# Summing the adaptive-norm modulation on VectorE beside the projections instead of on TensorE in attention

**Profiler page.** The page is one execution under the profiler, slowest core; times in us unless marked ns, Lnnn a source line. Parts: engine busy times, 40 slices in busy tenths (PEclk is TensorE's granted clock), DMA queues, the critical chain, the costliest instruction groups (busy, mean ns, idle before and its releaser), DMA issues.

```text
span 3276.9 us, 52054 instructions
## 1 busy us (share of the span) xinstructions
PE 3190.6 (97%) x21958; PEld 2795.1 (85%) x21958; DVE 1643.4 (50%) x2604; ACT 1353.4 (41%) x2149; POOL 179.3 (5%) x283
## 2 busy tenths in 40 slices
PE   6999999989999999999999999999999999999998
PEld 2788888864568799887579999999999999999998
DVE  2322233457662354445775765565555655555454
ACT  3422233344442354334554444444444444444443
POOL 3000000011001001000211000000000000000000
PEclk9999999999999999999999999999999999999999
DMA  9633222237753446332534555555555555555554
GB/s 376 233 119 122 90 97 90 82 125 275 272 196 110 160 149 206 131 126 102 187 117 164 179 187 186 181 188 197 195 193 187 173 193 194 194 194 193 196 193 158
DMA packets 153257, 566.08 MB, mean 173 GB/s; under 512 B 17568, under 2 KB 17696, under 8 KB 151488
## 3 DMA queue, kind: packets, MB, share of 16 engines
q1 hardware_dynamic: 146160, 529.52, 46.8%
q0 software_dynamic: 6864, 33.23, 2.9%
HBM read 550.10 MB, written 12.58 MB: 172 GB/s over the span
## 4 chain that ended last, share of the span: by engine, by line
PE 93%; DVE 3%; DMA 2%; ACT 1%; POOL 1%; issue 1%; SPq 0%; DVEq 0%; POOLq 0%; ACTq 0%
PE ps L804 20%; PE ps L806 20%; PE ps L805 20%; PE ps L793 7%; PE ps L795 7%; PE ps L794 7%; PE ps L714 2%; PE ps L925 2%; PE ps L888 1%; PE ps L911 1%; DMA sb_raw<-in_stream 1%; PE ps L904 1%; PE ps L879 1%; PE ps L721 1%; POOL sb_scr L1804 1%
## 5 line engine op out<-in xcount | busy, mean ns | idle before, releaser
L1363 DVE TENSOR_TENSOR sb_wlo<-sb_raw,sb_whi 128x1024 fp32r<-128x1024 f32 (+1 forms) x808 | 984.2, 1219 | 1265.7 <-ACT sb_whi L997 1264.5
L997 ACT ACTIVATE sb_whi<-sb_raw 128x1024 fp32r<-128x1024 f32 x812 | 853.8, 1053 | 1066.7 <-PE ps L806 841.4
L804 PE MATMUL ps<-sb_hn_hi,sb_whi 128*128 128x256 f32 (+4 forms) x2944 | 821.7, 279 | 4.7 <-DVE sb_hn_lo L1435 4.1
L805 PE MATMUL ps<-sb_hn_lo,sb_whi 128*128 128x256 f32 (+4 forms) x2944 | 820.5, 279 | 0.0
L806 PE MATMUL ps<-sb_hn_hi,sb_wlo 128*128 128x256 f32 (+4 forms) x2944 | 820.0, 279 | 0.0
L804 PEld LDWEIGHTS ps<-sb_hn_hi,sb_whi 128*128 128x128 f32 x2944 | 555.2, 189 | 5.6 <-DVE sb_hn_lo L1435 4.5
L806 PEld LDWEIGHTS ps<-sb_hn_hi,sb_wlo 128*128 128x128 f32 x2944 | 555.4, 189 | 0.0
L805 PEld LDWEIGHTS ps<-sb_hn_lo,sb_whi 128*128 128x128 f32 x2944 | 554.5, 188 | 0.0
L795 PE MATMUL ps<-sb_whi,sb_lo 128*128 128x512 f32 (+1 forms) x968 | 375.3, 388 | 0.0
L793 PE MATMUL ps<-sb_whi,sb_hi 128*128 128x512 f32 x896 | 354.3, 395 | 0.8 <-DVE sb_lo L1415 0.8
L794 PE MATMUL ps<-sb_wlo,sb_hi 128*128 128x512 f32 x896 | 349.2, 390 | 0.0
(11 more groups left out here) (271 smaller groups left out, 3989.6 us busy)
## 6 DMA issues: line engine op xcount, KB each, us to landing
sb_raw<-in_stream SPq DMA_DIRECT2D x896, 512.0 KB, 3.5
sb_T<-in_stream SPq DMA_DIRECT2D x47, 512.0 KB, 9.6
sb_lo_f<-in_stream SPq DMA_DIRECT2D x33, 512.0 KB, 6.1
sb_wlo_f<-in_stream SPq DMA_DIRECT2D x16, 512.0 KB, 5.9
sb_raw<-in_stream SPq DMA_DIRECT2D x18, 384.0 KB, 2.9
sb_T<-in_x POOLq DMA_DIRECT2D x1, 4096.0 KB, 17.9
z_scratch<-sb_scr POOLq DMA_DIRECT2D x16, 256.0 KB, 2.6
sb_zb<-z_scratch POOLq DMA_DIRECT2D x16, 256.0 KB, 2.9
```

The costliest lines, as they stand in the source:

```text
L804: PE.matmul(o, whi[:, s, w], xh, start=k == 0, stop=False)
L805: PE.matmul(o, whi[:, s, w], xl, start=False, stop=False)
L997: AC.activation(whi[:, s, 0:width], raw_of(n)[:, 0:width], ACT.Copy).then_inc(*hi.up((g.id, c)))
L1363: VE.tensor_tensor(wlo[:, s, 0:width], raw_of(n)[:, 0:width], whi[:, s, 0:width].bitcast(F32), ALU.subtract).then_inc(*lo.up((g.id, c)))
```

**Timings so far.**

| | before |
|---|---|
| median of 3 runs | 3280.22 us (3276.41 to 3283.01) |
| span of the profiled execution | 3276.9 us (fastest of the runs 3276.41 us) |
| TensorE busy | 3190.6 us, 97% |
| VectorE busy | 1643.4 us, 50% |
| ScalarE busy | 1353.4 us, 41% |
| GpSimd busy | 179.3 us, 5% |
| mean TensorE clock granted | 0.989 of full |
| HBM traffic | 172 GB/s over the span |
| TensorE share of the chain that ended last | 93% |

**Reference program.**

```python
sc, scc = silu(c), silu(c_ctx)                         # (1, 2048), (2048,)
for l in range(2):
    shift, scale, gate = split(sc @ w_ada[l] + b_ada[l], 3)        # w_ada[l]: 2048 x 6144
    shift_c, scale_c, gate_c = split(scc @ w_ada[l] + b_ada[l], 3)
    h = rms(x, norm_w[l]) * (1 + scale) + shift
    hc = rms(xc, norm_w[l]) * (1 + scale_c) + shift_c
    # projections of h and hc by w_in[l], w_qb[l], w_kvb[l]; three kinds of attention; gate by silu(z)
    x = x + gate * (merged @ w_out[l])
    if l == 0:
        xc = xc + gate_c * (merged_c @ w_out[l])
# then the second block: pooling, convolution, gates, FFN, on the latent tokens
```

**Patch.** Groups 8 to 19 and 21 to 23 leave attention. Beside the projections, VectorE multiplies each half of a modulation chunk by the condition's value of each row and adds it to a running sum of 128x512, one per condition (one only for the last three groups, which are gates of layer 1). Groups 8 to 16 go beside the projections of layer 0, 17 to 19 beside its output projection, 21 to 23 beside the first projections of layer 1. When a group's 8 chunks are in the sum, TensorE folds the 128 rows with one-column products by a column of ones, into a bank of the projection group that comes next, and VectorE adds the bias from there before that group's own product opens the bank. The extra raw buffers of attention are gone. Groups 0 to 7 and 20 stay as they were.

```diff
@@ -35,13 +35,14 @@
 CH = 1024
 RAW = 4
 RAW_OPEN = 8
-RAW_ATT = 3
 RING = 3
 LEAD = 2
 ADA_FIRST = 8
 ADA_ORDER = [0, 4, 1, 5, 2, 6, 3, 7] + list(range(8, 24))
 ADA_BETWEEN = 20
-ADA_PACE = ([4, 2, 2, 0] * 12, [2, 2, 2, 2, 0, 0] * 3)
+MOD_FIRST = list(range(8, 17))
+MOD_SEAM = [17, 18, 19]
+MOD_LAST = [21, 22, 23]
 BIAS_STEPS = ((6, 14), (2, 6))
 
 B_ORDER = [h for g in (0, 6) for a in range(g, g + 3) for h in (a, a + 3)]
...
@@ -308,6 +310,27 @@
         for p in self.pending:
             self.add("evac", *p)
         self.pending = []
+
+    def mod_queue(self, groups):
+        self.mods = [(g, c) for g in groups for c in range(8)]
+        self.whole = []
+
+    def mod(self, n=1):
+
+        for _ in range(n):
+            if self.mods:
+                g, c = self.mods.pop(0)
+                self.add("mod", g, c, len(self.loads))
+                self.loads.append(("mod", g, c))
+                if c == 7:
+                    self.whole.append(g)
+
+    def fold(self, after, tile):
+
+        if self.whole:
+            g = self.whole.pop(0)
+            self.add("fold", g, after, tile)
+            after.fold = g, tile
 
     def ada(self, g, c):
         self.add("ada", g, c, len(self.loads))
...
@@ -352,35 +375,39 @@
     pl.add("scale", 0, 3)
     for k in range(12, DT):
         pl.add("make", opening[0], k)
+    pl.mod_queue(MOD_FIRST)
     for _ in chunks:
-        pass
-    nada, full = [ADA_FIRST * 8], []
-
-    def ada_turn():
-        if full:
-            pl.add("ada_turn", full.pop())
-
-    def ada_some(n):
-        for _ in range(n):
-            g, c = divmod(nada[0], 8)
-            pl.ada(g, c)
-            nada[0] += 1
-            if c == 7 and g != ADA_BETWEEN:
-                pl.add("ada_row", g)
-                full.append(g)
+        g, c = pl.last_chunk
+        if g is opening[0]:
+            continue
+        pl.mod()
+        if c == g.nch - 1 and g is not opening[-1]:
+            after = opening[opening.index(g) + 1]
+            if after.kind != "kpe":
+                pl.fold(after, 3)
+    assert not pl.mods and not pl.whole
 
     for l, (first, second, third) in enumerate(layers):
         if l:
             pl.add("layer", l)
-            ada_some(4)
+            for c in range(4, 8):
+                pl.ada(ADA_BETWEEN, c)
             pl.add("scale", l, None)
+            pl.mod_queue(MOD_LAST)
             chunks = pl.chunks(first)
             next(chunks)
             pl.add("ada_row", ADA_BETWEEN)
             next(chunks)
             pl.add("ada_turn", ADA_BETWEEN)
             for _ in chunks:
-                pass
+                g, c = pl.last_chunk
+                if g.id > first[1].id and (c % 2 or g.kind in ("kvb", "ka")):
+                    pl.mod()
+                if c == g.nch - 1 and g is not first[-1]:
+                    after = first[first.index(g) + 1]
+                    if after.kind != "kpe":
+                        pl.fold(after, min(3, after.n // P - 1) if after.kind in X_KINDS else 3)
+            assert not pl.mods and not pl.whole
         pl.add("rq", l)
         pl.gemm(second)
         pl.flush()
...
@@ -388,29 +415,33 @@
         pl.left[l] = pl.owner
         pl.turn, pl.owner = 0, {0: None, 4: None}
         slots = slots_of(l)
-        att_from = len(pl.loads)
         for s in range(len(slots)):
             pl.add("score", l, slots, s)
-            ada_turn()
-            if s < len(ADA_PACE[l]):
-                ada_some(ADA_PACE[l][s])
             pl.add("att", l, slots, s)
             if s >= len(slots) - 3:
                 pl.add("make", third[0], s - len(slots) + 3)
-        more = (RAW + RAW_OPEN) + RAW_ATT * l
-        pl.more.append((att_from, len(pl.loads), list(range(more, more + RAW_ATT))))
         chunks = pl.chunks(third, 3)
         for s in range(len(slots), len(slots) + 4):
             pl.add("att", l, slots, s)
             next(chunks)
         pl.add("attended", l, slots)
+        if l == 0:
+            pl.mod_queue(MOD_SEAM)
         for _ in chunks:
-            pass
+            g, c = pl.last_chunk
+            if l == 0:
+                pl.mod()
+                if c == g.nch - 1 and g is not third[-1]:
+                    pl.fold(third[third.index(g) + 1], 3)
         if l == 0:
+            between = iter(range(4))
+            pl.fold(layers[1][0][0], 2)
             for n, p in zip((2, 1, 1, 0), pl.pending):
                 pl.add("evac", *p)
-                ada_some(n)
+                for _ in range(n):
+                    pl.ada(ADA_BETWEEN, next(between))
             pl.pending = []
+            assert not pl.mods and not pl.whole
         pl.flush()
     pl.add("tail")
     pl.gemm(mix)
...
@@ -618,14 +644,18 @@
             return T[:, T_QA:T_QA + 4, 256:512] if h else T[:, T_QB:T_QB + 4, 256:512]
         return PT0[:, h, :, :]
 
-    def arow_of(g):
-        return SC[:, 11, :] if g < ADA_FIRST or g == ADA_BETWEEN else HF[:, 15, :]
-
-    ada_opens = {8: 0, 21: 1}
-    keys_last = [next(g for g in pl.groups if g.kind == "wkvb" and g.layer == l and g.index == 2) for l in range(DEPTH)]
+    arow = SC[:, 11, :]
 
     def ada_bank(g):
-        return 6 + g % 2 if g < ADA_FIRST else 4 if g == ADA_BETWEEN else 7
+        return 6 + g % 2 if g < ADA_FIRST else 4
+
+    def sums_of(g, t):
+
+        i = 2 * (g % 2) + t
+        return SC[:, 8 + i, :] if g in MOD_SEAM else T[:, T_VA + i, :]
+
+    def streams_of(g):
+        return 1 if g in MOD_LAST else 2
 
     drains = {"z": "a", "kpe": "a", "ckv": "av", "cq0": "av", "cq1": "av", "kvb": "av", "qb": "av", "ka": "av",
               "qa": "av", "va": "a", "wqb": "av", "wkvb": "av", "wout": "v", "u": "a", "gc": "a", "ya": "v", "v": "v",
...
@@ -680,12 +710,12 @@
                 was = pl.loads[pl.before[n]]
                 if was[0] == "ada":
                     SP.wait_ge(*ada_used.at(was[1], was[2]))
+                elif was[0] == "mod":
+                    SP.wait_ge(*v_ev.at("mod", was[1], was[2]))
                 else:
                     SP.wait_ge(*lo.at(was[0].id, was[1]))
-            elif h >= (RAW + RAW_OPEN):
-                SP.wait_ge(*used.at("done", keys_last[(h - (RAW + RAW_OPEN)) // RAW_ATT].id))
             width = CH
-            if what[0] != "ada":
+            if what[0] not in ("ada", "mod"):
                 g, c = what
                 width = min(g.kpc, g.kt - c * g.kpc) * g.width
             SP.dma_start(raw_of(n)[:, 0:width], d["stream"][n][:, 0:width]).then_inc(*raw_in[h].up(n))
...
@@ -718,8 +746,20 @@
         def ada_turn(g):
             PE.wait_ge(*a_ev.at("arow", g))
             for m in range(4):
-                mm = PE.matmul(PS[:, ada_bank(g), 2 * m:2 * m + 2], arow_of(g)[:, m * P:(m + 1) * P], C("sum4"),
+                mm = PE.matmul(PS[:, ada_bank(g), 2 * m:2 * m + 2], arow[:, m * P:(m + 1) * P], C("sum4"),
                                start=True, stop=True)
+            mm.then_inc(*e_ev.up(("ada", g)))
+
+        def fold(g, after, tile):
+
+            PE.wait_ge(*v_ev.at("mod", g, 7))
+            if after.before is not None:
+                banks_left(after.before)
+            n = streams_of(g)
+            for m in range(4):
+                for t in range(n):
+                    mm = PE.matmul(PS[:, after.base + tile, n * m + t:n * m + t + 1], sums_of(g, t)[:, m * P:(m + 1) * P],
+                                   C("one"), start=True, stop=True)
             mm.then_inc(*e_ev.up(("ada", g)))
 
         def mean(tag, buf, first, last, *keys):
...
@@ -769,6 +809,11 @@
                 PE.wait_ge(*v_ev.at("rstd", "x"))
             if g.before is layer_last[0]:
                 PE.wait_ge(*v_ev.at("ada", ADA_BETWEEN))
+
+        def folded(g, k, t):
+
+            if k == 0 and g.fold is not None and t == g.fold[1]:
+                PE.wait_ge(*v_ev.at("ada", g.fold[0]))
 
         def chunk(g, c):
             m = g.m0 + c
...
@@ -788,6 +833,7 @@
                 if g.kind in X_KINDS:
                     wh, wl = whi[:, s, w0:w0 + g.width], wlo[:, s, w0:w0 + g.width]
                     for t in range(g.n // P):
+                        folded(g, k, t)
                         o = PS[:, g.base + t, 0:g.width]
                         xt = slice(P * t, P * t + P)
                         PE.matmul(o, xh[:, xt], wh, start=k == 0, stop=False)
...
@@ -1000,7 +1048,7 @@
             AC.wait_ge(*ada_used.at(g, 7))
             if g:
                 AC.wait_ge(*e_ev.at("ada", g - 1))
-            AC.activation(arow_of(g), PS[:, ada_bank(g), :], ACT.Copy).then_inc(*a_ev.up(("arow", g)))
+            AC.activation(arow, PS[:, ada_bank(g), :], ACT.Copy).then_inc(*a_ev.up(("arow", g)))
 
         def square(tag, k):
             acc, bufs, n, _, npool = squares_of(tag)
...
@@ -1057,6 +1105,8 @@
             elif g.kind == "kpe":
                 kpe(g, p)
             elif g.kind == "va":
+                if p == 0:
```

(58 more changed lines are left out.)

**Predicted.** The prediction took TensorE to bound the projections and, nearly full, attention of layer 0, where VectorE takes over after the change. It summed 3280 - 55 (attention) + 27 (folds) + 8 (lateness) = 3260 us, range 3236 to 3290.

**Effect.** Faster: a run takes 1.0% less time than it did.

The kernel after took 3251.95 us (median of 4 runs, 3248.15 to 3254.57) against 3279.51 us before, a ratio of 0.9898 with a 95% interval of 0.9858 to 0.9937: the medians differ by 28 us and the interval allows 21 to 47. That is 8 us under the predicted time. The profiled execution spans 3249.7 us, at a mean granted clock of 0.986.

The account below looks back on a forecast made before the run.

Parts of the forecast that it names:

- Attention was paced by TensorE, and the modulation was on its path: Attention of layer 0: TensorE nearly full, 93.5 of 100 us, 24 of these modulation products; VectorE has 70 of 100.
- A wait of 8.7 us for the first modulation load: Where attention opens: one wait of 8.7 us for a modulation load, counted among what the change removes.
- VectorE becomes the limit at 84% of attention: Attention of layer 0: VectorE's about 155 us of work at 84% busy needs some 185 us instead of 220.
- Layer 1: Attention of layer 1: 10 us off, as VectorE is already close to its limit there.
- Folds, forecast 27 us: Added on TensorE: 12 folds of 16 short records and 3 of 8, 1.85 us per 16, all on the path.
- VectorE beside the projections, busy for 5.0 of 5.3 us per chunk: Projections: four multiply-adds, 3.0 us, join VectorE's 2.0 us per chunk and fit beside 5.3 us of matmuls.
- 8 us of lateness: Projections: VectorE's evacuations and splits run late at times; 8 us allowed.
- The strongest case for slower: Projections: some 46 busy chunks each 0.9 us longer, 41 us instead of 8, 3293 us; slower by over 0.2%: 0.20.

**Why the prediction came out, and which steps missed.**

The kernel became 28 us faster, from 3280 to 3252 us, because TensorE was nearly full in attention and 57 us of its work left there: in attention of layer 0 it was busy for 225.2 of 234.7 us before and for 167.9 of 184.8 us after. That stage shrank by 50 us and attention of layer 1 by 6, while TensorE took on 25 us of folds on the projections' path. The forecast was 3260 us: 55 us off attention, 27 us for the folds and 8 us for VectorE running late. In the traces the two attentions gave 56 us and the output projection of layer 1 another 3, while the opening, the projections and the seam between the layers cost 30 instead of 35.

**Attention was paced by TensorE, and the modulation was on its path.** That held. With the modulation loads left out, attention of layer 0 fell from 234.7 to 227.6 us, although DMA was then nearly idle; with the products cut to 16 columns as well it fell to 205.1; in the kernel after it is 184.8. So the width of the products made 22 us. The last 20 us are the products' short rest, 9.9 us of TensorE's time, and the 12 turns of a bank into columns, 13.5 us, less 3 us that TensorE now idles more. The expectation that the wide products and the load waits alone make 35 to 45 of the 50 us failed; the turns and the short rest count nearly as much as the columns.

**A wait of 8.7 us for the first modulation load.** Misread. The 8.7 us are how long the load took in the chain of waits; TensorE had other products for most of it and stood idle for 3.5 us. In layer 1 the load on the chain took 8.0 us and TensorE idled for 0.7; with the loads left out that stage took 130.3 us against 130.1. The forecast took the 8.7 us into the length before and not into the length after, so the 185 us that it gave the stage do not rest on it.

**VectorE becomes the limit at 84% of attention.** The length came out, 185 us forecast and 184.8 measured, but partly by luck: VectorE had 151.7 us of work and not 155, and was busy for 82% of the stage and not 84. The gain was 49.9 us and not 45 because the stage before ended at 961 us and not at about 955. Nor is VectorE the limit alone. With 19 us less of its work attention fell to 175.0 us, and with two thirds of TensorE's transposes left out to 179.3 us. Were VectorE the limit, the second would have changed nothing and the first twice as much. A share read off the fullest stretch was a good bound on the loop here, but it names no limiting engine.

**Layer 1.** Forecast 10 us, measured 6.3. TensorE lost 12 us of work there (122.1 to 109.9 us) and idled 6 us more. This term was mis-sized.

**Folds, forecast 27 us.** Measured near 25: a fold of 16 records takes 1.84 us, one of 8 takes 0.95. The forecast's own numbers, 12 times 1.85 and 3 times half of that, also give 25; the 27 was a slip. And the 1.85 us was luck: it was read from 16 wide modulation products, 512 columns each in strips of 32, and not from one-column products. That all of it is on the path is shown: with one product of the 8 left per fold, the stages with folds became 21.9 us shorter, and the lengths of the products left out give 21.4. A fold stands between two projection groups, where TensorE has nothing else to overlap.

**VectorE beside the projections, busy for 5.0 of 5.3 us per chunk, and 8 us of lateness.** The share was too dark. Over 273 us of projections VectorE was busy for 203 us, 74%, not 94%: back to back a multiply-add takes 0.68 us (four in 2.73 us), not 0.75; its other work was 85 us in 273, 1.7 us per chunk and not 2.0, the mean of the busiest stretch; and with folds and narrow groups between them the chunks came 5.8 us apart (47 in 273 us). The 8 us of lateness were nearer. With the multiply-adds cut to 8 columns, the stages that hold them became 3.5 us shorter. Against the kernel before, the same stages grew by 30.2 us, of which the folds are 25, so 5 us are the most that is left for the sums. The strongest case for slower asked 41. VectorE had spent 176 of 273 us waiting for ScalarE's split of the weights; that wait shrank to 49 us, and TensorE was busy throughout.

So the kernel came out 8 us under the forecast mostly because what was added cost 5 us less; attention gave 1 us more than forecast, and 3 us are the spread told below.

What stays open: how the last 20 us of attention divide between the turns, their copies and the switching, and why the sums still cost 3.5 us. The 2.9 us by which the output projection of layer 1 became shorter are no gain of the change: in nine traces, none of which edits that stage, it took 87.9 to 92.0 us.

**What to carry to other kernels.**

Work that only feeds a later stage should go to the engine that idles in the stage where the main engine is full without it. Its price is what it leaves on the full engine (here a fold of 1.84 us per group) and a little lateness (3.5 us), not its own 287 us. When work leaves a loop over several engines, count everything that it brings to the pacing engine, the turns and short rests as well as the wide products, and expect the loop to close up on a mix of engines rather than on one. A load of 8.7 us on the chain of waits is not a wait of 8.7 us: look up how long the engine stood idle for it. An estimate of a busy share should use the mean of the stretch and the back-to-back pitch; both errors went the same way here.

**What the runs showed of the hardware.**

**A VectorE instruction that took 5.66 us beside GpSimd, and a lower clock behind it.** At 795 us an addition of 2 elements per partition, 0.16 us in the median of 36, took 5.66 us while GpSimd worked through additions of its own; TensorE then waited 5.20 us for a copy behind it, and its eight transposes took 1.94 us instead of 1.06. The timeline of the kernel after:

```profile
794.99 5.66 DVE L1790 TENSOR_TENSOR sb_stat<-sb_stat 128x2 f32<-128x2 f32 x1
795.14 5.49 POOL L1989 TENSOR_TENSOR sb_bias<-sb_bias,sb_const 128x256 f32<-128x256 f32 x8
...
801.98 1.09 PE L971 MATMUL ps<-sb_const,sb_p 128*128 128x128 f32 x4 [5.20 <-DVE sb_ptc L1803]
...
804.85 1.94 PE L971 MATMUL ps<-sb_const,sb_p 128*128 128x128 f32 x8 [0.62 <-DVE sb_ptc L1803]
```

Busy time and granted clock around that, first of the kernel after, then of the kernel before, whose VectorE stood still as long (5.45 us from 798.33 us):

```profile
800.80:811.00 10.20, 8.40 (x34) 5.29 (x35) 8.14 (x31) 5.68 (x20) 0.00 (x0) 0.50 0.01 2
```

```profile
803.00:814.00 11.00, 8.03 (x58) 4.81 (x55) 10.14 (x35) 6.64 (x22) 0.75 (x2) 1.00 0.74 285
```

In the kernel before, modulation products filled part of the gap, TensorE idled for 1.78 us at a stretch, and the clock stayed at 2.4 GHz; after 5.20 us of idling it was 1.2 GHz for 10.2 us. The net loss is small: with one product per fold and with multiply-adds of 8 columns these eight additions of GpSimd's met other VectorE work, no addition beside them took over 0.4 us, and the stage took 183.7 and 182.5 us, 1 to 2 us less. There TensorE's longest wait was 2.52 us, and 3 to 7 us at 1.2 GHz came behind it all the same.

Over the whole stage the clock went from 0.98 to 0.96, and to 0.92 with two thirds of the transposes left out or, in the kernel before, with the modulation products cut to 16 columns: part of what is taken off TensorE is given back in clock. The Trainium skill, "TensorE: Matmul & The Clock Gate", What's actually happening, says that a hardware block sets the share of clock pulses by how busy the array has been; the trace agrees, as the clock fell behind the idle stretch. The Trainium skill, "SBUF — State Buffer", SBUF: two separate sides, says that VectorE and GpSimd share a port pair as an exclusive lock, also for a VectorE instruction with two SBUF inputs against a GpSimd one that reads SBUF; the 5.66 us beside GpSimd's 5.49 us agree. That the lock is the cause is not shown: no run here took GpSimd's work away, and why VectorE stood still for all eight of GpSimd's additions and not for one is open.
